# A hybrid pooling and neighbourhood-attention encoder layer: weights read from host-made blocks, keeps spread over three rounds, norms and table loads first

## The chip, the cores and the metric

The kernel runs on the 8 cores of one Trainium2 chip. Every core runs the same program on its own batch element (one prompt sequence of 8192 tokens and one sample sequence of 2048), with its own copy of the weights, and no core talks to another. The metric is the device time of the slowest core in microseconds (us).

## What is computed

```python
def _layer(x, ...):                                   # x: (S, 1024), S = 8192 or 2048
    z = rmsnorm(x, norm_mix) @ w_in                   # (S, 4096): p, q, k, v (512 each), gates 2 x 1024
    p, q, k, v, g = split(z)
    gates = sigmoid(g + b_gate)                       # g_pool, g_na
    pool_out = multiscale_pool(p, w_grp, scale) @ w_pool_proj      # windows 2, 4, 8, 16
    na_out = neighbourhood_attention(q, k, v, rpb) @ w_na_proj     # 8 rows x 16 columns, 8 heads of 64
    x = x + (g_pool * pool_out + g_na * na_out) @ w_out
    hid = square(relu(rmsnorm(x, norm_mlp) @ w_ff1))  # (S, 4096)
    return x + hid @ w_ff2
y = rmsnorm(layer(x), norm_final)                     # float32 in and out
```

## The kernel before

The 10240 tokens of a core are 20 stages of 512 tokens (`NS`). A stage is `stage_g` (gates, pool and attention projections), `stage_mid` (w_out, second norm, and K, V, P, Q for the next stages) and `stage_ff` (the MLP in two halves, with the attention of the next stage woven in: one unit of scores or values every other group of matmuls).

**Weights.** All weights are 27 used blocks (`NBLK` 28) of 128 x 4096 bf16 (1 MB): K, V, P, Q, four gate blocks `BG`, `BPP` and `BNP` (pool and attention projections), two `BWO`, and 16 MLP blocks 12 to 27. A ring `wring` of `NB` = 5 slots is filled in the order of the list `order`: `ws_release` frees a slot and `ws_fill` at once asks for the next block. In its first rounds a block is cast from the float32 input by a DMA that Pool issues (`cast_block`, L281); each such DMA reads 128 partitions x 8 rows of 512 floats (the gate blocks come as two DMAs with rows of 256 floats, the projections as 4 rows of 1024 floats, cut by the same `max_dma_last_dim`). `keep_at[b]` says in which of its uses a block is kept: then ACT's queue writes the slot to the DRAM copy `wbs` (`keep_block`, L285), and from the next use on SP loads it from there as bf16 (L440). Before, the 11 blocks outside the MLP (`BPP` has its own path through `fold`) are kept in round 0, and of the 16 MLP blocks six in round 1 and ten in round 2.

**Start.** The x tiles 0 to 5, `g1b` and half of the bias tables are loaded by SP (L1025, L314, L329); the two other quarters of the bias table go to the same two buffers in `gsc` after ACT's Exp of the first two (L334). `p_norm` of a tile is a Square with a row sum on ACT (L476), two small Pool operations (L479, L482) and one DVE operation (L489); then PE transposes (L500), the result is copied (L471 by ACT, L473 by DVE), and K (L548), V (L570), P (L607) and Q (L722) follow. V goes to DRAM (`v_store`, L580) and back in the attention's block layout (`v_gather`, L590, ten DMAs). `t_first` and `t_kind` (L355, DVE) build the attention's tables, `fold` (L1108, L1112, L1122) multiplies the grouped pool weights into `BPP`, and the attention of stage 0 (L636, L641, L647, L661, L672) runs alone, with nothing woven in. In `stage_g(0)` the hooks `g_hooks` build three more tables and store each (`t_keep`, L367), and the DMA transposes of the next x tiles (L528) are issued by SP behind these stores.

All engines run their lists in program order; every wait is a semaphore wait at the head of an instruction.

Of the kernel before, what the change touches and what calls it, by code (L numbers as in the profile page):

```python
# [6 lines left out]
F32 = mybir.dt.float32  # L7
# [151 lines left out]

def _bias_strips(rpb):  # L160
    out = np.zeros((8, 3, 16, 24, 16), np.float32)
    d = np.arange(16)[:, None] - np.arange(16)[None, :] + 15
    for o, off in enumerate(OFFS):
        ok = (d + off >= 0) & (d + off <= 30)
        for r in range(15):
            out[:, o, :, 4 + r, :] = np.where(ok[None], rpb[:, 14 - r, :][:, np.clip(d + off, 0, 30)], 0.0)
    p = np.arange(128)
    full = np.zeros((128, 24, 256), np.float32)
    for h in range(8):
        for o in range(3):  # L170
            kr, kc = (p // 16, p % 16) if o < 2 else (p % 64 // 8, p // 64 * 8 + p % 8)
            rows = 7 - kr[:, None] + np.arange(16)[None, :]
            full[:, 2 * h + o if o < 2 else 16 + h, :] = out[h, o][kc[:, None], rows].reshape(128, 256)
    return full

def build_nc(seq_lens):
# [18 lines left out]
    w_in = din("w_in", (D, 4096))  # L195
# [90 lines left out]

    def kview(w, r0, c0, ncol=512):
        return w[r0:r0 + 1024, c0:c0 + ncol].rearrange("(kc p) n -> p kc n", p=128)

    def block_srcs(b):  # L290
        v8 = lambda t: t.rearrange("p (kc n) -> p kc n", kc=8)
        if b in (BK, BV, BP, BQ):
            return [(v8, kview(w_in, 0, {BK: 1024, BV: 1536, BP: 0, BQ: 512}[b]))]
        if b in BG:
            bi = BG.index(b)
            out = []
            for br in range(2):
# [12 lines left out]
        ch, kg = (r - 4) // 2, (r - 4) % 2  # L310
        return [(v8, kview(w_ff2, (half * 2 + kg) * 1024, ch * 512))]
# [722 lines left out]
    t_load(0)  # L1034
    t_load(1)
# [18 lines left out]
    WGN, WGT = ["rl0"], ["rl1"]  # L1054
    p_norm(0)
# [4 lines left out]
    p_norm(3)  # L1060
    ws_fill(1)
# [17 lines left out]
    t_load(2)  # L1079
    t_load(3)  # L1080
# [21 lines left out]
    def fold():  # L1102
        bt = nbank()

        def fwt(e):
            ins = None
            for g in range(4):
                ins = e.transpose(out=pb16(bt, 512)[:, g * 128:(g + 1) * 128], in_=wgn[:, g, :], identity=ident[:])  # L1108
            return ins
        P.op("pe", fwt, reads=WGN + ["ident"], writes=["ps%d" % bt])  # L1110
        for g in range(4):
            P.op("dve", lambda e, g=g: e.tensor_scalar(out=wgt[:, g, :], in0=pb16(bt, 512)[:, g * 128:(g + 1) * 128],  # L1112
                                                       scalar1=psT[:, g:g + 1], scalar2=1.0 / POOL_W[g],
                                                       op0=ALU.mult, op1=ALU.mult),
                 reads=["ps%d" % bt, "psT"], writes=WGT)
        slot, wkey = ws_acquire(BPP)
        P.fence("act", ["xp2", "xp3"])
        P.fence("dve", ["xp2", "xp3"])
        for g in range(4):
            for ch in range(2):  # L1120
                b = nbank()
                P.op("pe", lambda e, g=g, ch=ch, b=b, W=wk4(slot): e.matmul(  # L1122
                    out=pb(b), lhsT=wgt[:, g, :], rhs=W[:, g, ch * 512:(ch + 1) * 512], start=True, stop=True),
                    reads=WGT + [wkey], writes=["ps%d" % b])
                evac_copy(xn2f[:, g * 1024 + ch * 512:g * 1024 + (ch + 1) * 512], pb(b), reads=["ps%d" % b], writes=["xn2T"])
        ws_release(slot)
    fold()
# [87 lines left out]
```

How the kernel before makes its waits and increments, by code:

```python
    def replay(self, name, e):  # L127
        for waits, fn, sem, amount in self.eng[name]["ops"]:
            for (s, v) in waits:
                e.wait_ge(s, v)
            ins = fn(e)
            if ins is not None:
                ins.then_inc(sem, amount)
```

## Time and profile before

| | us |
|---|---|
| profiled execution, device time | 4362.81 |
| its span, slowest core (core 2) | 4361.3 |
| spans of the 8 cores | 4341.5 to 4361.3 |
| runs shown (two) | 4361.07 and 5128.07, median 4744.57 |
| PE busy | 4195.4 (96% of the span) |
| DVE, ACT, POOL busy | 1993.1, 1346.7, 491.3 |

A profile line names a source line (L548), the engine, the operation, the tile written and the tiles read, how often (x), and the busy time or the idle time before it with the releaser, that is, what ended the wait. PE's matmuls are the bulk: a warm one with 512 columns takes about 0.216 us of PE time. "DMA share" is the mean busy share of the core's 16 DMA engines; above 1 means that the records of packets of different queues overlap. q0 is Pool's queue (casts), q1 SP's, q10 ACT's (keeps); a "packet" is one descriptor.

### The profile page before, as it was taken

Reading aid. Unit: us, or ns where it says so; the run is one execution under the profiler, and the core shown is the slowest. Engines: PE = TensorE matmul, PEld = TensorE weight load, DVE = VectorE, ACT = ScalarE, POOL = GpSimd, SP = SyncE. Lnnn points to the kernel's source line nnn. Section 1 sums busy time; section 2 is a strip of 40 time slices with the busy share of each in tenths; the row PEclk is TensorE's granted clock in tenths of the full one; section 3 lists DMA queues with packets and bytes.
Section 4 is the critical chain, followed back from the end, with each engine's and each line's share of the span. In section 5 each row is a group of like instructions: output and inputs, shape, how many; then the busy total and the mean of one; then the engine's idle time right before and its main releaser. Section 6 shows DMA issues by size and latency. Waiting matters only on the chain.

```text
span 4361.3 us, 66924 instructions; the slowest of 8 cores (4341.5 to 4361.3 us)
## 1 busy us (share of the span) xinstructions
PE 4195.4 (96%) x24124; PEld 1960.0 (45%) x24124; DVE 1993.1 (46%) x2962; ACT 1346.7 (31%) x2076; POOL 491.3 (11%) x620
## 2 busy tenths in 40 slices
PE   5699989999999999999999999999999999999999
PEld 2344444444444444444444444444444444444444
DVE  3544444444444444444444444444445444445443
ACT  2323232233233333333333233333323232333321
POOL 1021211010101111010202010101010101010000
PEclk9799999999999999999999999999999999999999
DMA  9998988855564646464646464646556565545443
GB/s 204 218 180 204 175 212 193 223 189 188 175 193 169 189 170 207 158 209 151 213 155 204 153 213 160 204 169 190 178 197 190 181 208 180 193 166 201 154 171 119
DMA packets 275996, 807.66 MB, mean 185 GB/s; under 512 B 94424, under 2 KB 173272, under 8 KB 206296
## 3 DMA queue, kind: packets, MB, share of 16 engines
q1 hardware_dynamic: 211672, 717.23, 50.2%
q0 software_dynamic: 59968, 56.79, 10.0%
q10 hardware_dynamic: 4032, 29.36, 1.9%
q8 instruction: 198, 3.24, 0.3%
q14 instruction: 126, 1.03, 0.1%
HBM read 751.92 MB, written 88.78 MB: 193 GB/s over the span
## 4 chain that ended last, share of the span: by engine, by line
PE 89%; DMA 6%; issue 2%; DVE 1%; SPq 1%; ACT 1%; POOL 0%; ACTq 0%; DVEq 0%; POOLq 0%
PE psum L983 25%; PE psum L956 24%; PE psum L820 12%; PE psum L894 6%; PE psum L840 6%; PE psum L548 3%; PE psum L570 3%; PE psum L607 3%; PE psum L722 3%; PE psum L636 2%; DMA wring<-w_ff 2%; PE psum L661 2%; DMA vd<-vst 1%; DMA vtok<-vd 1%; PE psum L500 1%
## 5 line engine op out<-in xcount | busy, mean ns | idle before, releaser
L983 PE MATMUL psum<-wring,arena 128*128 128x512 bf16 x5120 | 1161.2, 380 | 17.7 <-DMA wring<-w_ff 17.7
L956 PE MATMUL psum<-xn2T,wring 128*128 128x512 bf16 x5120 | 1164.6, 381 | 3.5 <-DMA wring<-w_ff 2.5
L983 PEld LDWEIGHTS psum<-wring,arena 128*128 128x128 bf16 x5120 | 478.6, 98 | 569.3 <-issue 24.2
L963 DVE TENSOR_TENSOR arena<-rl 128x512 bf16<-128x512 f32 x640 | 473.9, 742 | 568.8 <-ACT rl L961 567.5
L956 PEld LDWEIGHTS psum<-xn2T,wring 128*128 128x128 bf16 x5120 | 479.9, 98 | 558.1 <-issue 14.8
L961 ACT ACTIVATE rl<-psum 128x512 f32<-128x512 f32 x640 | 382.1, 597 | 753.8 <-PE psum L956 590.0
L820 PE MATMUL psum<-xnT,wring 128*128 128x512 bf16 x2560 | 607.0, 380 | 0.0
L641 ACT ACTIVATE pTs<-psum 128x1024 bf16<-128x1024 f32 x320 | 327.4, 1024 | 835.2 <-PE psum L636 797.9
L988 DVE TENSOR_TENSOR xr<-psum,xr 128x512 f32<-128x512 f32 x320 | 221.3, 691 | 630.5 <-PE psum L983 628.4
L479 POOL TENSOR_SCALAR var<-ssq 128x1 f32<-128x1 f32 x240 | 65.8, 274 | 3227.6 <-ACT xs L476 3222.5
L825 ACT ACTIVATE gsc<-psum,hbT 128x512 f32<-128x512 f32 x320 | 219.0, 685 | 569.8 <-PE psum L820 535.2
L820 PEld LDWEIGHTS psum<-xnT,wring 128*128 128x128 bf16 x2560 | 251.0, 98 | 303.5 <-issue 3.0
L647 DVE TENSOR_TENSOR pTs<-pTs,tab 128x1024 bf16<-128x1024 bf16 x320 | 241.9, 756 | 203.3 <-ACT pTs L641 203.3
L844 DVE SCALAR_TENSOR_TENSOR gsc<-gsc,psum 128x512 f32<-128x512 f32 x320 | 215.7, 686 | 258.4 <-ACT gsc L825 167.2
L894 PE MATMUL psum<-wring,arena 128*128 128x512 bf16 x1280 | 281.5, 381 | 7.1 <-DMA wring<-wbs 4.7
L476 ACT ACTIVATE xs<-xr 128x1024 bf16<-128x1024 f32 x160 | 168.4, 1053 | 330.1 <-DVE xr L899 198.1
L482 POOL TENSOR_TENSOR rstd<-var,nhalf 128x1 f32<-128x1 f32 x240 | 197.3, 822 | 35.6 <-POOL var L479 0.2
L894 PEld LDWEIGHTS psum<-wring,arena 128*128 128x128 bf16 x1280 | 125.4, 98 | 160.3 <-issue 11.1
L840 PE MATMUL psum<-arena,wring 128*128 128x512 bf16 x640 | 164.2, 379 | 14.9 <-ACT gsc L825 14.9
L489 DVE SCALAR_TENSOR_TENSOR xs<-xr,rstd,g2b 128x1024 bf16<-128x1024 f32 x80 | 102.7, 1284 | 161.1 <-POOL rstd L482 154.1
L661 PEld LDWEIGHTS psum<-vtok,pTs 128*128 128x128 bf16 x2560 | 122.3, 99 | 109.4 <-issue 42.0
L840 PE MATMUL psum<-arena,xn2T 128*128 128x512 bf16 x640 | 165.6, 381 | 4.2 <-DVE gsc L844 4.2
(87 smaller groups left out, 2785.1 us busy)
## 6 DMA issues: line engine op xcount, KB each, us to landing
wring<-wbs SPq DMA_DIRECT2D x487, 1024.0 KB, 6.1
wring<-w_ff POOLq DMA_DIRECT2D x42, 1024.0 KB, 20.9
xr<-x SPq DMA_DIRECT2D x80, 512.0 KB, 6.8
y<-xr SPq DMA_DIRECT2D x80, 512.0 KB, 3.2
xa<-x SPq DMA_DIRECT2D x76, 512.0 KB, 8.1
wbs<-wring ACTq DMA_DIRECT2D x27, 1024.0 KB, 11.3
xn2T<-wbs SPq DMA_DIRECT2D x19, 1024.0 KB, 8.6
vd<-vst SPq DMA_DIRECT2D x19, 520.0 KB, 9.1
```

Of the source, the lines that this page charges most:

```text
L641: P.op("act", lambda e: e.activation(out=pTs[:, pslot, :].rearrange("p (x h q) -> p h x q", h=2, q=128), in_=psum[:, pair * 512:pair * 512 ...
L647: P.op("dve", lambda e: e.tensor_tensor(out=pv_, in0=pv_, in1=tab[:, :, v0:v0 + 2, 2 * m:2 * m + 2, :].rearrange("p r v h q -> p r v (h q) ...
L820: ins = e.matmul(out=pb2(b), lhsT=WG[:, k, col0:col0 + 128], rhs=xn(u0, k), start=(k == 0), stop=(k == 7))
L825: P.op("act", lambda e, b=b, br=br, gb_=gb_, bcol=bcol: e.activation(out=tg[:, br, gb_, :], in_=pb(b), func=AF.Tanh, bias=hbT[:, bcol:bcol ...
L840: ins = e.matmul(out=pb(b2), lhsT=Wp[:, k, m * 128:(m + 1) * 128], rhs=src[:, k, :], start=(k == 0), stop=(k == 3))
L844: P.op("dve", lambda e, b2=b2, br=br, gb_=gb_: e.scalar_tensor_tensor(out=ug[:, br, :], in0=tg[:, br, gb_, :], scalar=1.0, in1=pb(b2), op0 ...
L894: ins = e.matmul(out=pb(b), lhsT=mT[:, k, tl * 128:(tl + 1) * 128], rhs=W[:, k, :], start=(k == 0), stop=(k == 7))
L956: ins = e.matmul(out=pb(b), lhsT=W[:, k, c4 * 128:(c4 + 1) * 128], rhs=xn2T[:, k, :], start=(k == 0), stop=(k == 7))
L961: P.op("act", lambda e, b=b, rs_=rs_: e.activation(out=rl[:, rs_, :], in_=pb(b), func=AF.Relu), reads=["ps%d" % b], writes=["rl%d" % rs_])
L963: P.op("dve", lambda e, rs_=rs_, hc=hc: e.tensor_tensor(out=hidT[:, hc, :], in0=rl[:, rs_, :], in1=rl[:, rs_, :], op=ALU.mult), reads=["rl ...
L983: ins = e.matmul(out=pb(b), lhsT=hidT[:, kg * 8 + k, tl * 128:(tl + 1) * 128], rhs=W[:, k, :], start=(kg == 0 and k == 0), stop=(kg == 1 a ...
L988: P.op("dve", lambda e, b=b, xv=xv: e.tensor_tensor(out=xv, in0=pb(b), in1=xv, op=ALU.add), reads=["ps%d" % b, "xr%d" % tl], writes=["xr%d ...
```

## The change

1. The host lays the weights out as `wblk`, 28 blocks of 128 x 4096 float32, in the order in which a ring slot holds them. A cast is one DMA that reads whole rows of 16 KB per partition, which `max_dma_last_dim=8192` cuts in two pieces of 2048 floats.
2. `keep_at` spreads the keeps: of the MLP blocks four in round 0, eight in round 1, four in round 2; `BNP`, `BG[1]`, `BWO[0]` in round 1, `BG[3]` and `BWO[1]` in round 2. That makes 32 MLP casts (42 before) and 19 others (12 before, four of them as two DMAs).
3. The squares and the small Pool operations of the x tiles 0 to 3 stand ahead of all transposes, those of tiles 4 and 5 ahead of the third cast; their unused output goes to `arena`, not to `xs`.
4. All four quarters of the bias table are loaded at the start, into four buffers (two in `arena`).
5. The transposes and scalings of the grouped pool weights stand ahead of `t_first`, and `fold` right behind the Q projection, ahead of `t_kind(2)`.

```diff
+def _weight_blocks(w_in, w_pp, w_np, w_out, w_ff1, w_ff2):
+    out = np.zeros((NBLK, 128, 4096), np.float32)
+
+    def put(b, w):
+        out[b] = w.reshape(-1, 128, w.shape[1]).transpose(1, 0, 2).reshape(128, 4096)
...
     def cast_block(dst, b, wkey):
-        for i, (vf, src) in enumerate(block_srcs(b)):
-            P.op("pool", lambda e, vf=vf, src=src: e.dma_start(out=vf(dst), in_=src, max_dma_last_dim=8192),
-                 writes=[wkey], dsem=wkey, joined=i > 0)
+        P.op("pool", lambda e: e.dma_start(out=dst, in_=wblk[b], max_dma_last_dim=8192), writes=[wkey], dsem=wkey)
...
-    T4 = (GSC[0:3], GSC[3:6])
+    T4 = (GSC[0:3], GSC[3:6], HID[0:6], HID[6:12])
+    T4V = [gsc[:, 0:1536], gsc[:, 1536:3072], arena[:, 0:3072].bitcast(F32), arena[:, 3072:6144].bitcast(F32)]
...
     keep_at = {b: 0 for b in range(NBLK)}
+    keep_at.update({BNP: 1, BG[1]: 1, BG[3]: 2, BWO[0]: 1, BWO[1]: 2})
     for n_ in range(16):
-        keep_at[12 + n_] = 1 if n_ % 3 == 0 else 2
+        keep_at[12 + n_] = (0, 1, 2, 1)[n_ % 4]
...
-    def rms_rstd(src, srckey, col, jslot):
-        P.op("act", lambda e: e.activation(out=xs[:, jslot, :], in_=src, func=AF.Square, scale=1.0 / 32,
+    def rms_rstd(src, srckey, col, jslot, junk=None):
+        sq, sqkey = junk or (xs[:, jslot, :], "xs%d" % jslot)
+        P.op("act", lambda e: e.activation(out=sq, in_=src, func=AF.Square, scale=1.0 / 32,
                                            accum_out=ssq[:, col:col + 1]),
-             reads=[srckey], writes=["ssq%d" % col, "xs%d" % jslot])
+             reads=[srckey], writes=["ssq%d" % col, sqkey])
...
-    t_load(0)
-    t_load(1)
+    for i in range(4):
+        t_load(i)
...
     def p_norm(j):
-        norm_prep(xp[j], XPK[j], j % 2, g1b, "g1b", j % 2)
+        norm_apply(xp[j], XPK[j], j, g1b, "g1b", j % 2)
...
+    for j in range(4):
+        rms_rstd(xp[j], XPK[j], j, 0, (arena[:, 8192:9216], "oT"))
     p_norm(0)
     p_norm(1)
     a_tr(0, True)
     p_norm(2)
     a_tr(1, True)
     p_norm(3)
+    for j in (4, 5):
+        rms_rstd(xp[j], XPK[j], j, 0, (arena[:, 8192:9216], "oT"))
     ws_fill(1)
...
     t_exp(0)
     t_exp(1)
-    t_load(2)
-    t_load(3)
...
+    fold_weights()
     t_first()
     q_proj(0)
+    fold()
     t_kind(2)
     t_keep(2)
...
-    fold()
     reserved.update((2, 3))
```

How it moves instructions, at three places. First Pool's list at the start, behind the norms of x tile 3 (`var`, `rstd` are the small operations of a tile; the casts write `wring`); before:

```order
L482 TENSOR_TENSOR rstd<-var,nhalf 128x1
L281 DMA wring<-w_in 128x8x512
L1062 DMA rl<-w_pool_grp 128x4x128
L281 DMA wring<-w_in 128x8x512
L281 DMA wring<-w_pool_proj 128x4x1024
L479 TENSOR_SCALAR var<-ssq 128x1
```

and of the change:

```order
L474 TENSOR_TENSOR rstd<-var,nhalf 128x1
L297 DMA wring<-wblk 128x2x2048
L1089 DMA rl<-w_pool_grp 128x4x128
L297 DMA wring<-wblk 128x2x2048 x7
L471 TENSOR_SCALAR var<-ssq 128x1
```

Before, the first row is tile 3's and the last belongs to tile 4; in the change the first row is tile 5's, and no operation of the six first tiles stands behind a cast other than the first two.

Second SP's list at the start, from the loads of x tiles 4 and 5 (to `pTs`) to the stores of V (`vd`); before:

```order
L1025 DMA pTs<-x0 128x1024 x2
L329 DMA gsc<-rpb 128x1536 x2
L314 DMA psT<-pool_scale 128x4
L314 DMA mrow<-c_mrow 128x64
L314 DMA mcol<-c_mcol 128x96
L314 DMA bgT<-b_gate 128x16
L314 DMA pfac<-c_fac 128x48
L1044 DMA vd<-vst 128x2x520 x2
L514 DMA xa<-x0 128x1024 x2
L329 DMA gsc<-rpb 128x1536 x2
L580 DMA vd<-vst 128x2x520
L580 DMA vd<-vst 128x4x520
```

and of the change:

```order
L1020 DMA pTs<-x0 128x1024 x2
L319 DMA gsc<-rpb 128x1536 x2
L319 DMA arena<-rpb 128x1536 x2
L303 DMA psT<-pool_scale 128x4
L303 DMA mrow<-c_mrow 128x64
L303 DMA mcol<-c_mcol 128x96
L303 DMA bgT<-b_gate 128x16
L303 DMA pfac<-c_fac 128x48
L1039 DMA vd<-vst 128x2x520 x2
L509 DMA xa<-x0 128x1024 x2
L575 DMA vd<-vst 128x2x520
L575 DMA vd<-vst 128x4x520
```

The two later table loads have moved from just ahead of the V stores to just behind the x tiles.

Third DVE's list between the copies of P and the first table product of the attention (`tab` rows are table products, `rl` the pool weights, `xn2T` the folded block); before:

```order
L473 CAST pTb<-psum 128x512 x2
L355 TENSOR_TENSOR tab<-xr 64x1024 x4
L355 TENSOR_TENSOR tab<-xr 32x1024 x4
L473 CAST qh<-psum 128x512 x2
L355 TENSOR_TENSOR tab<-xr,arena 128x1024 x6
L1099 TENSOR_SCALAR hbT<-bgT 128x16
L1112 TENSOR_SCALAR rl<-psum,psT 128x128 x4
L473 CAST xn2T<-psum 128x512 x4
L747 MEMSET pTb 128x4x8
```

and of the change:

```order
L464 CAST pTb<-psum 128x512 x2
L1054 TENSOR_SCALAR rl<-psum,psT 128x128 x4
L345 TENSOR_TENSOR tab<-xr 64x1024 x4
L345 TENSOR_TENSOR tab<-xr 32x1024 x4
L464 CAST qh<-psum 128x512 x2
L464 CAST xn2T<-psum 128x512 x4
L345 TENSOR_TENSOR tab<-xr,arena 128x1024 x6
L1126 TENSOR_SCALAR hbT<-bgT 128x16
L742 MEMSET pTb 128x4x8
```

The scalings now stand ahead of both sets of table products, and the copies of the folded block ahead of the second set.

## Rows read from the trace of the kernel before

**Rows 1.** Windows: span, busy us (instructions) of PE to POOL, PE clock, DMA share, GB/s.
```profile
0.00:150.00 150.00, 77.14 (x546) 42.26 (x547) 66.10 (x116) 44.35 (x59) 19.57 (x32) 0.79 1.02 200
150.00:250.00 100.00, 79.81 (x365) 35.40 (x364) 46.97 (x67) 24.71 (x42) 11.22 (x20) 0.89 0.97 234
250.00:450.00 200.00, 197.33 (x1149) 91.86 (x1148) 96.80 (x135) 63.09 (x97) 35.48 (x42) 1.00 0.94 182
450.00:620.00 170.00, 152.10 (x912) 70.34 (x910) 68.93 (x102) 46.60 (x71) 26.52 (x29) 0.95 0.97 182
620.00:830.00 210.00, 196.28 (x1110) 90.51 (x1109) 93.58 (x132) 60.05 (x93) 28.68 (x31) 0.96 0.91 215
830.00:3300.00 2470.00, 2459.32 (x14232) 1148.54 (x14231) 1138.65 (x1708) 792.24 (x1228) 271.49 (x336) 1.00 0.56 184
```

**Rows 2.** Timeline of PE, start: start us, us, instructions, [idle before <-releaser].
```profile
30.23 9.94 PE L548 MATMUL psum<-xnT,wring 128*128 128x512 bf16 x32 [14.97 <-DMA wring<-w_in]
49.45 1.01 PE L500 MATMUL psum<-ident,xs 128*128 128x128 bf16 x8 [8.39 <-DVE xs L489]
53.29 8.66 PE L548 MATMUL psum<-xnT,wring 128*128 128x512 bf16 x32 [0.94 <-DVE xnT L473]
85.24 7.07 PE L722 MATMUL psum<-xnT,wring 128*128 128x512 bf16 x32 [2.53 <-ACT pTb L471]
102.80 3.57 PE L1122 MATMUL psum<-wring,rl 128*128 128x512 bf16 x8 [10.27 <-DVE rl L1112]
115.06 0.60 PE L661 MATMUL psum<-vtok,pTs 128*128 128x65 bf16 x8 [4.51 <-DMA vtok<-vd]
187.01 1.87 PE L840 MATMUL psum<-arena,xn2T 128*128 128x512 bf16 x4 [4.19 <-DVE gsc L844]
212.53 5.79 PE L570 MATMUL psum<-wring,xnT 128*128 128x512 bf16 x16 [15.43 <-ACT gsc L825]
```

**Rows 3.** Timeline of POOL at the start: third, fourth and fifth cast, tile 4.
```profile
17.56 0.96 POOL L281 DMA_DIRECT2D wring<-w_in  x1
30.21 0.90 POOL L281 DMA_DIRECT2D wring<-w_in  x1 [10.93 <-issue]
46.09 0.75 POOL L281 DMA_DIRECT2D wring<-w_pool_proj  x1 [14.97 <-issue]
46.91 0.22 POOL L479 TENSOR_SCALAR var<-ssq 128x1 f32<-128x1 f32 x1
```

**Rows 4.** Timeline of SP's queue: later table loads, V stores, V gathers.
```profile
68.23 1.70 SPq L329 DMA_DIRECT2D gsc<-rpb  x2
70.17 3.40 SPq L580 DMA_DIRECT2D vd<-vst  x2
89.08 20.34 SPq L590 DMA_DIRECT2D vtok<-vd  x10
```

**Rows 5.** Chain that ended last: start us, us, what.
```profile
73.19 30.40 DMA vd<-vst
105.76 9.16 DMA vtok<-vd
168.09 13.41 DMA tabd<-tab
193.85 16.73 DMA xnT<-xs
```

**Rows 6.** DMA view, 500 to 540 us: queue, packets, MB, share of 16 engines.
```profile
q0 software_dynamic: 5091, 5.13, 95.2%
q10 hardware_dynamic: 288, 2.10, 13.4%
```

**Rows 7.** DMA view, 107 to 112 us (casts of half gate blocks alone).
```profile
q0 software_dynamic: 1022, 0.52, 100.9%
```

**Rows 8.** DMA view, 10 to 19 us (x loads beside the first casts).
```profile
q1 hardware_dynamic: 515, 1.91, 62.5%
q0 software_dynamic: 511, 0.52, 42.2%
```

**Rows 9.** Timeline of PE: MLP blocks in stage 0, waits in stages 1 and 2.
```profile
299.61 3.63 PE L983 MATMUL psum<-wring,arena 128*128 128x512 bf16 x16
303.07 0.40 PE L661 MATMUL psum<-vtok,pTs 128*128 128x65 bf16 x8
303.31 3.62 PE L983 MATMUL psum<-wring,arena 128*128 128x512 bf16 x16
306.86 0.40 PE L636 MATMUL psum<-qh,kT 64*128 64x128 bf16 x8
307.19 3.63 PE L983 MATMUL psum<-wring,arena 128*128 128x512 bf16 x16
...
478.47 0.60 PE L661 MATMUL psum<-vtok,pTs 128*128 128x65 bf16 x8 [5.52 <-DMA vtok<-vd]
597.72 2.72 PE L983 MATMUL psum<-wring,arena 128*128 128x512 bf16 x6 [10.04 <-DMA wring<-w_ff]
708.14 0.60 PE L661 MATMUL psum<-vtok,pTs 128*128 128x65 bf16 x8 [5.12 <-DMA vtok<-vd]
```

**Rows 10.** Waits of PE over the span: us in total, times, longest.
```profile
PE psum L983 <- DMA wring<-w_ff: 17.7, 3, 10.0
PE psum L956 <- DMA wring<-w_ff: 2.5, 1, 2.5
```

More of the change, by code:

```diff
@@ L158, in _table_masks @@
     return row, col
+def _weight_blocks(w_in, w_pp, w_np, w_out, w_ff1, w_ff2):
+    out = np.zeros((NBLK, 128, 4096), np.float32)
+    def put(b, w):
+        out[b] = w.reshape(-1, 128, w.shape[1]).transpose(1, 0, 2).reshape(128, 4096)
+    for b, c0 in ((BK, 1024), (BV, 1536), (BP, 0), (BQ, 512)):
+        put(b, w_in[:, c0:c0 + 512])
+    for i, b in enumerate(BG):
+        put(b, np.concatenate([w_in[:, 2048 + br * 1024 + i * 256:2304 + br * 1024 + i * 256] for br in range(2)], axis=1))
+    put(BPP, w_pp)
+    put(BNP, w_np)
+    for i, b in enumerate(BWO):
+        put(b, w_out[:, i * 512:i * 512 + 512])
+    for half in range(2):
+        for i in range(4):
+            put(12 + half * 8 + i, w_ff1[:, (half * 4 + i) * 512:(half * 4 + i + 1) * 512])
+        for ch in range(2):
+            for kg in range(2):
+                r0 = (half * 2 + kg) * 1024
+                put(16 + half * 8 + ch * 2 + kg, w_ff2[r0:r0 + 1024, ch * 512:ch * 512 + 512])
+    return out
 def _bias_strips(rpb):
@@ L194, in build_nc @@
     norm_mix = din("norm_mix", (D,))
-    w_in = din("w_in", (D, 4096))
+    wblk = din("wblk", (NBLK, 128, 4096))
     b_gate = din("b_gate", (128, 16))
@@ L487, in norm_prep, with norm_apply @@
         rms_rstd(src, srckey, col, xsslot)
+        norm_apply(src, srckey, col, gb, gkey, xsslot)
+    def norm_apply(src, srckey, col, gb, gkey, xsslot):
         xsv = xs[:, xsslot, :]
@@ L1033, in build_nc @@
             load(g1b[:], norm_mix.partition_broadcast(128), "g1b")
-    t_load(0)
-    t_load(1)
+    for i in range(4):
+        t_load(i)
     load(psT[:], pool_scale, "psT")
@@ L1046, in build_nc, with fold_weights, fwt, fold @@
              reads=VST[0:2], writes=["vd%d" % (0 if c0 == 0 else NS)], dsem="vz%d" % c0)
+    def fold_weights():
+        bt = nbank()
+        def fwt(e):
+            ins = None
+            for g in range(4):
+                ins = e.transpose(out=pb16(bt, 512)[:, g * 128:(g + 1) * 128], in_=wgn[:, g, :], identity=ident[:])
+            return ins
+        P.op("pe", fwt, reads=WGN + ["ident"], writes=["ps%d" % bt])
+        for g in range(4):
+            P.op("dve", lambda e, g=g: e.tensor_scalar(out=wgt[:, g, :], in0=pb16(bt, 512)[:, g * 128:(g + 1) * 128],
+                                                       scalar1=psT[:, g:g + 1], scalar2=1.0 / POOL_W[g],
+                                                       op0=ALU.mult, op1=ALU.mult),
+                 reads=["ps%d" % bt, "psT"], writes=WGT)
+    def fold():
+        slot, wkey = ws_acquire(BPP)
+        P.fence("act", ["xp2", "xp3"])
+        P.fence("dve", ["xp2", "xp3"])
+        for g in range(4):
+            for ch in range(2):
+                b = nbank()
+                P.op("pe", lambda e, g=g, ch=ch, b=b, W=wk4(slot): e.matmul(
+                    out=pb(b), lhsT=wgt[:, g, :], rhs=W[:, g, ch * 512:(ch + 1) * 512], start=True, stop=True),
+                    reads=WGT + [wkey], writes=["ps%d" % b])
+                evac_copy(xn2f[:, g * 1024 + ch * 512:g * 1024 + (ch + 1) * 512], pb(b), reads=["ps%d" % b], writes=["xn2T"])
+        ws_release(slot)
     def p_norm(j):
-        norm_prep(xp[j], XPK[j], j % 2, g1b, "g1b", j % 2)
+        norm_apply(xp[j], XPK[j], j, g1b, "g1b", j % 2)
     wgn = rl[:, 0, 0:256].bitcast(BF16).rearrange("p (g d) -> p g d", g=4)
@@ L1100, in build_nc @@
          reads=["bgT"], writes=["hbT"])
[L1102 to L1126, printed above, removed]
-    fold()
     reserved.update((2, 3))
```

44 lines of the change are left out of this document (8 added, 36 removed).

## Prediction

> **What bounds the kernel now.** I read the windows first. PE is the bound: from 830 to 3300 us it is busy 2459.32 of 2470 us while the DMA engines are at 0.56 [rows 1], so nothing that this change does can help there: no matmul is added or removed. What it can reach is PE's idle time ahead of 830 us: 150 − 77.14 = 72.9 us up to 150, 20.2 up to 250, 17.9 in 450 to 620, 13.7 in 620 to 830 [rows 1]. In all these windows the DMA share is 0.91 or more. The timeline of PE says what each wait was: K's weights 14.97 us, the norm of x tile 4 8.39, the folded pool weights 10.27, V back from DRAM 4.51, and in stage 0's gates 4.19 and 15.43 [rows 2]; in stages 1 and 2 the MLP casts, 17.7 + 2.5 = 20.2 us [rows 10], and V twice, 5.52 + 5.12 = 10.6 us [rows 9]. The waits that follow late (after 830 us) the change does not touch.
>
> **What a cast costs.** Between 500 and 540 us 5091 descriptors of 2 KB (read) took 95.2% of 16 engines [rows 6]: 0.952 x 40 x 16 / 5091 = 0.120 us each, and 64 per engine make 7.66 us a block. The half gate blocks' descriptors read 1 KB: 1.009 x 5 x 16 / 1022 = 0.079 us [rows 7], 128 per engine, 10.1 us a block. A line through both is 0.038 us fixed and 0.041 us per KB read, so a descriptor of 8 KB should take 0.366 us; 16 per engine make **5.9 us a block**. Bounds: 7.66 us (no gain from length), and 4.8 us if it went like the keeps, whose 288 descriptors took 0.134 x 40 x 16 / 288 = 0.298 us [rows 6]. I take the line, since it comes from casts; [rows 6] also gives that a keep, 8 descriptors per engine, costs 2.4 us.
>
> The Trainium skill, "DMA: Bandwidth & Descriptors", Specifications, speaks against a gain: it puts the least size for line rate at 512 B, which both layouts exceed. The two rows differ from that, since by bytes alone the 1 KB descriptor would have taken 0.060 and not 0.079 us; by the page a cast would stay at 7.66 us.
>
> **Sharing.** From 10 to 19 us SP's queue finished 515 descriptors and Pool's 511 [rows 8]: the engines take them one for one. So an x row (4 KB; 0.625 x 9 x 16 / 515 = 0.175 us) now waits behind one of 0.366 us in place of 0.120. Six x tiles and `g1b` are 7 x 8 = 56 descriptors per engine, the first two casts 2 x 16 = 32: 32 x (0.366 + 0.175) + 24 x 0.175 = 21.5 us, so with some 2 us of issue and landing tile 3 lands near 21 and tile 5 near 24 us. K's block lands by 12. Weights no longer hold K back, x does.
>
> **Start, term by term.** In the change ACT squares four tiles ahead of the first copy, so K starts at 21 + about 3.5 (square, copy, transposes) = 24.5 instead of 30.23. K's first half takes 9.94 [rows 2]. Between it and the second half at 53.29 [rows 2] lay 13.1 us, of which 8.39 were the wait for tile 4's norm: Pool sat "issue" for 10.93 and 14.97 us at its fourth and fifth casts, and tile 4's operation stood behind them at 46.91 [rows 3]. It now stands ahead of the third cast, and 4.7 us are left: second half at 39, 14 us earlier. V and P follow unbroken; the 2.53 at 85.24 was ACT waiting for the later table loads, which are now early. Q then starts at 68.5 (85.24 before), and `fold` follows at 75.5 with its weights scaled, where 10.27 us were lost: it ends by 80 (106.4 before). Up to here it is 27 us. Then V is late: its second store is issued at about 59 (73.19 before). It took 30.40 us [rows 5], behind two table loads of 0.75 MB in the same queue [rows 4], and then alternating with casts and keeps. Without the loads, and with longer but fewer cast descriptors, I take 17 us (bounds 10 and 30), then about 17 for the gathers, whose ten issues alone took 20.34 us [rows 4] and of which half must follow the store. First values at **93 instead of 115.06: −22 us**, bounds −34 (only PE's own chain holds) and −8 (30 us store). Pool's freed "issue" time costs nothing, since casts queue in one order anyway. The third cast, now behind tile 5's norm at about 27 us, lands near 37, P needs it at 59: covered; uncovered it would cost the difference one for one. The six products of `t_kind(2)` stay ahead of the first attention product on DVE as before: nothing.
>
> **Stage 0's gates.** The 15.43 us at 212.53 are ACT's squares behind SP's transposes (16.73 us), these behind a table store (13.41) [rows 5]. Both are DMA times under load; five keeps of 1 MB leave round 0's G and mid stages, and each cast takes a quarter less engine time. Of the 19.6 us I take **−6**, bounds 0 and −14.
>
> **MLP casts.** Six casts back to back at 7.66 us meet a PE that uses a block every 7.6 us (299.61 to 307.19, 32 matmuls and two pieces of attention [rows 9]), with keeps on top: hence the 20.2 us. In round 1 twelve casts replace sixteen, at 5.9 us: 71 us in place of 123 of engine time. In round 2 four replace ten. **−17**, bounds −5 and −20.
>
> **Added work.** Seven more casts outside the MLP, in stages 1 and 2, 5.9 us of engine time each against about 2.4 us for a load (8 descriptors of 8 KB per engine at the keeps' 0.298 us); they lie in gate and mid stages with slack in the DMA queues and 4 blocks ahead. Nothing; bound +4. Four MLP keeps enter round 0 (2.4 us of engine time each), hidden by a PE that lost only 2.7 us from 250 to 450 [rows 1]. The V waits of stages 1 and 2: fewer bytes in the way, longer descriptors in the way: 0, bounds −10 and +12.
>
> **Sum**: 22 + 6 + 17 = 45 us. The profiled execution's span is 4361.3 and its time 4362.81, so the span goes to 4316 and the time to **4318 us**. The median shown, 4744.57, is the middle of two runs, 4361.07 and 5128.07; the profiled execution agrees with the first, the forecast is for such a run.
>
> **Rivals.**
> (A) *The layout does nothing for the engines*: a cast stays at 7.66 us (the page's rule above; the gate blocks still gain). For it: only two sizes measured. Then order alone works: the wait for tile 4 (8.4), part of the table loads' 10 us, 12 in all; 2 in the gates; 5 in the MLP from fewer casts in round 1. 19 us: 4344 us. Chance 0.14.
> (B) *All waits ahead of 830 us shrink to their floor*: 34 + 14 + 20 + 10 = 78 us: 4285. For it: DMA share is near 1 wherever PE waits, against it the gathers' issue time. Chance 0.10.
> (C) *Small rows starve, slower than before*. A V store is 32 rows per engine of 1040 B, the gathers of a block 32 more; one for one behind casts each row waits 0.366 − 0.120 = 0.246 us more, 15.7 us in each stage in which q0 never runs empty. In stages 0, 1, 2 that is 47 us more before PE's values, and half of it eats the start's gain. It decides if q0 is busy through all stores: then −45 + 47 + 10 = +12: 4375. For it: casts queue 5 deep now that Pool does not sit; against it: q0's total work falls. Chance 0.08.
> My forecast, 4292 to 4340: 0.68.
>
> **Numbers.** The likeliest is 4318. A range of 4290 to 4350 holds the forecast, (A) and a part of (B)'s neighbourhood. Under 2% (87 us) this kernel's measurement cannot tell a change from none, and 87 us need more than (B): faster 0.05. Slower by 2% needs 4448, far beyond (C): 0.03. Same: 0.92.
>
> **What would show it.** K starts at 22 to 27 us and its second half under 15 us later (the order works); Pool without "issue" waits; q0's time per 8 KB descriptor near 0.37 us ((A) has 0.48); V's second store under 20 us; first L661 at 85 to 101; no wait over 3 us for a cast in stages 1 and 2. Waits for `vtok` over 10 us in stages 1 and 2 would speak for (C). The prediction is wrong if PE's busy time changes or if new waits come after 830 us.

## The result and the profile after

| | before | changed |
|---|---|---|
| device time, median of all runs | 4745.21 us (12 runs) | 4495.02 us (13 runs) |
| lowest | 4356.92 | 4373.25 |
| ratio of the times, 95% interval | 1 | 1.0041 [1.0023, 1.0059] |
| profiled execution, span | 4361.3 | 4369.0 |

The medians of all runs can't be compared: in most executions of either kernel the cores of a die run at a lower clock, and all ratios and waits here leave these cores out. The changed kernel is 0.4% slower, about 18 us. The forecast was 4318 us, with a range of 4290 to 4350; the profiled execution took 4370.54 us.

Each profile below is that of one core, and the cores differ. The slowest cores of the two profiles lie 7.7 us apart, the medians of the two dies 15.5 and 14.8 us (4349.7 and 4349.2 before, 4365.2 and 4364.0 changed): the slowest core before was an outlier. So what is added up from these two cores comes to less than 18 us. Where it matters, the spread over the eight cores is given.

The windows of the changed kernel, with the columns of [rows 1]:

```profile
0.00:150.00 150.00, 70.54 (x476) 37.66 (x476) 60.34 (x104) 40.92 (x55) 13.62 (x28) 0.77 0.87 186
150.00:250.00 100.00, 80.17 (x400) 36.53 (x398) 49.87 (x74) 25.27 (x40) 11.67 (x20) 0.86 0.74 195
250.00:450.00 200.00, 181.34 (x1061) 84.17 (x1059) 82.43 (x122) 54.98 (x84) 30.22 (x35) 0.97 0.92 184
450.00:620.00 170.00, 153.91 (x907) 71.33 (x908) 68.62 (x106) 49.98 (x76) 23.93 (x28) 0.95 0.94 207
620.00:830.00 210.00, 205.11 (x1176) 95.12 (x1175) 93.80 (x143) 66.66 (x104) 27.26 (x34) 0.99 0.80 218
830.00:3300.00 2470.00, 2459.30 (x14240) 1148.88 (x14237) 1138.39 (x1705) 789.75 (x1222) 270.29 (x336) 1.00 0.57 184
```

After 830 us nothing moved (2459.30 against 2459.32 us busy). PE's idle time rose by 6.6 us up to 150 and by 16.0 us from 250 to 450, and fell by 1.8 and 8.8 us in the two windows after that. The timeline of PE names the waits:

```profile
25.33 8.63 PE L543 MATMUL psum<-xnT,wring 128*128 128x512 bf16 x32 [7.28 <-ACT xnT L462]
...
40.26 9.69 PE L543 MATMUL psum<-xnT,wring 128*128 128x512 bf16 x32 [0.94 <-DVE xnT L464]
...
76.84 10.21 PE L602 MATMUL psum<-xnT,wring 128*128 128x256 bf16 x48 [10.46 <-ACT vst L462]
...
125.38 0.60 PE L656 MATMUL psum<-vtok,pTs 128*128 128x65 bf16 x8 [22.23 <-DMA vtok<-vd]
...
195.44 1.56 PE L835 MATMUL psum<-arena,xn2T 128*128 128x512 bf16 x4 [2.68 <-DVE gsc L839]
...
218.70 5.79 PE L565 MATMUL psum<-wring,xnT 128*128 128x512 bf16 x16 [12.78 <-ACT gsc L820]
...
284.74 0.60 PE L656 MATMUL psum<-vtok,pTs 128*128 128x65 bf16 x8 [15.07 <-DMA vtok<-vd]
...
461.26 5.66 PE L565 MATMUL psum<-wring,xnT 128*128 128x512 bf16 x16 [14.07 <-ACT gsc L820]
...
515.58 0.40 PE L656 MATMUL psum<-vtok,pTs 128*128 128x65 bf16 x8 [3.33 <-DMA vtok<-vd]
...
699.71 5.30 PE L565 MATMUL psum<-wring,xnT 128*128 128x512 bf16 x16 [3.25 <-DMA xnT<-xs]
```

K's second half starts 13 us earlier than before (53.29 in [rows 2]), and yet the first product with V comes 10.3 us later (115.06 there). No MLP block is waited for any more (20.2 us in [rows 10]). In their place stand 15.07 us for V in stage 0 (6.70 to 16.56 over the cores), where before PE lost 1.46 us and not to V:

```profile
264.33 0.40 PE L661 MATMUL psum<-vtok,pTs 128*128 128x65 bf16 x8 [1.46 <-DVE pTs L647]
```

and 14.07 us in stage 1's gates (14.07 to 25.89 over the cores), where there was no wait. SP's queue at the start:

```profile
27.27 14.38 SPq L1039 DMA_DIRECT2D vd<-vst  x2
...
76.94 1.53 SPq L575 DMA_DIRECT2D vd<-vst  x2
```

and DVE's timeline from K's copies to V's:

```profile
53.02 0.56 DVE L331 TENSOR_TENSOR xr<-mrow,mcol 128x384 bf16<-128x384 f32 x1 [8.10 <-DMA mcol<-c_mcol]
...
75.92 0.10 DVE L1106 MEMSET vst<- 128x48 bf16 x1 [13.74 <-DMA vd<-vst]
76.12 1.89 DVE L464 CAST vst<-psum 128x512 bf16<-128x512 f32 x3
```

DVE first waits for the small table `mcol`, behind four table loads, and then 13.74 us for the two stores of zeros (L1039), rows of 1040 B that SP issued from 27 us on and that landed at 76. V's copies, and its stores, come only then. The second of these, in the chain that ended last, takes longer than the 30.40 us of [rows 5] (over the cores 26.9 to 36.7 us, before 19.6 to 30.4). The first line is the zeros':

```profile
28.79 46.84 DMA vd<-vst
...
78.10 36.68 DMA vd<-vst
...
116.14 9.10 DMA vtok<-vd
```

The DMA view from 10 to 22 us (columns of [rows 8]) shows how the engines share:

```profile
q0 software_dynamic: 342, 1.34, 71.2%
q1 hardware_dynamic: 340, 1.23, 30.3%
```

342 descriptors against 340: one for one, as in [rows 8], but now Pool's takes 0.712 x 12 x 16 / 342 = 0.400 us. From 500 to 540 us it is 0.647 x 40 x 16 / 996 = 0.416 us:

```profile
q0 software_dynamic: 996, 3.84, 64.7%
```

### The profile page after: what moved, and what is told of

Its sections match the earlier page's. It is cut to its first block, busy times and chain, and to the rows that moved or that the text cites. A ratio compares the mean times of both kernels' runs of the same rounds, so it can differ in the third digit from the quotient of the medians.

```text
span 4369.0 us, 66917 instructions; the slowest of 8 cores (4357.4 to 4369.0 us)
## 1 busy us (share of the span) xinstructions
PE 4191.0 (96%) x24124; PEld 1958.3 (45%) x24124; DVE 1979.8 (45%) x2962; ACT 1348.1 (31%) x2076; POOL 476.8 (11%) x613
## 4 chain that ended last, share of the span: by engine, by line
PE 89%; DMA 6%; SPq 2%; DVE 1%; issue 1%; ACT 1%; POOL 0%; DVEq 0%; ACTq 0%; POOLq 0%
PE psum L978 26%; PE psum L951 25%; PE psum L815 11%; PE psum L889 6%; PE psum L835 6%; PE psum L717 3%; PE psum L543 3%; DMA vd<-vst 3%; PE psum L602 3%; PE psum L565 3%; PE psum L631 2%; PE psum L656 2%; DMA xnT<-xs 1%; SPq L523 1%; DMA vtok<-vd 1%
## 5 line engine op out<-in xcount | busy, mean ns | idle before, releaser
L656 PE MATMUL psum<-vtok,pTs 128*128 128x65 bf16 x2560 | 133.2, 196 | 55.0 <-DMA vtok<-vd 40.6
L565 PE MATMUL psum<-wring,xnT 128*128 128x512 bf16 x640 | 152.0, 393 | 32.7 <-ACT gsc L820 26.9
```

Of the source, the lines that this page charges most:

```text
L565: ins = e.matmul(out=pb(b), lhsT=xnT[:, k, col:col + 128], rhs=W[:, k, :], start=(k == 0), stop=(k == 7))
L656: ins = e.matmul(out=pb(bo, ocol, ocol + 65), lhsT=pTs[:, pslot, base:base + 128], rhs=vtok[:, ks, cb, h, :], start=(i == 0), stop=(i == 3))
```

## The experiments

The theories after the result: **C**, long cast descriptors starve whatever small transfers stand beside them (V's zeros, store and gathers, and the transposes); **S**, the start's loss is an order of SP's queue, small loads behind 3 MB of tables; **K**, the new keeps put casts where transposes are waited for. All ratios are to the kernel before.

### Small loads first

```diff
-    for i in range(4):
-        t_load(i)
     load(psT[:], pool_scale, "psT")
     load(mrow[:], c_mrow, "mrow")
     load(mcol[:], c_mcol, "mcol")
     load(bgT[:], b_gate, "bgT")
     load(pfac[:], c_fac, "pfac")
+    for i in range(4):
+        t_load(i)
```

> The changed kernel with the five small loads (psT, mrow, mcol, bgT, pfac) issued by SP ahead of the four table loads. Theory S (start): the small loads stand behind 3 MB of table loads; mcol lands at 53 us, DVE's masks wait 8.1 us for it, and K's copies, V and its store stand behind the masks. Then mcol lands before 40 us, V's second store is issued near 62 us in place of 76.9, the first L656 runs at 108 to 116 us in place of 125.4, and the time falls by 9 to 15 us. Rival C (long cast descriptors starve the small rows): the store is issued earlier but lands as late as before; the first L656 stays above 120 us and the time moves by less than 4 us.

Measured: ratio 1.0039 [1.0023, 1.0055], as the changed kernel. V's stores are issued from 58.83 us in place of 76.94, which is where the prediction had them, and PE is ready for V 10 us earlier; but the first value comes at 124.53:

```profile
124.53 0.60 PE L656 MATMUL psum<-vtok,pTs 128*128 128x65 bf16 x8 [31.19 <-DMA vtok<-vd]
```

```profile
59.99 40.98 DMA vd<-vst
...
102.33 22.07 DMA vtok<-vd
```

The second store took 40.98 us and landed at 100.97, 14 us ahead of the changed kernel's; then the last gather took 22.07 us in place of 9.10, and V was back no earlier (first values over the cores at 122.99 to 125.91, in the changed kernel at 123.16 to 125.44). So S is true of the issue and worth nothing alone. What holds V up lies behind the issue, as C has it; that it is the length of the casts' descriptors, the mixed lengths below show.

### Short pieces

```diff
-        P.op("pool", lambda e: e.dma_start(out=dst, in_=wblk[b], max_dma_last_dim=8192), writes=[wkey], dsem=wkey)
+        P.op("pool", lambda e: e.dma_start(out=dst, in_=wblk[b], max_dma_last_dim=2048), writes=[wkey], dsem=wkey)
```

> The changed kernel with casts cut in pieces of 512 floats (2 KB read, 1 KB written) from the same blocks of whole rows; nothing else moved. Theory C: small rows no longer wait behind 8 KB descriptors, so V's second store takes about 25 us in place of 36.7, and the waits of 15.1 us (V, at 285 us) and 14.1 us (transposes, at 461 us) fall to under 5 us each; in return q0's descriptors cost about 0.12 us each (7.7 us a block) and PE waits 5 to 20 us for casts. Rival L (row locality, not descriptor length, makes a cast cheap): q0's descriptors cost 0.10 us or less (6.4 us a block) and no wait for casts comes back. Time within 10 us of the changed kernel by both, below it by L.

Measured: ratio 0.9999 [0.9983, 1.0014], 0.4% or 18 us below the changed kernel, where at most 10 were expected. V's second store took 18.4 us, the first value comes at 111.71, PE's wait at V in stage 0 is 1.42 us, the transposes' 5.49. In return weights are waited for, 24.6 us in all, more than the 20 expected:

```profile
111.71 0.60 PE L656 MATMUL psum<-vtok,pTs 128*128 128x65 bf16 x8 [8.26 <-DMA vtok<-vd]
...
429.86 4.97 PE L565 MATMUL psum<-wring,xnT 128*128 128x512 bf16 x16 [5.49 <-ACT gsc L820]
...
596.84 3.18 PE L978 MATMUL psum<-wring,arena 128*128 128x512 bf16 x7 [11.39 <-DMA wring<-wblk]
...
669.18 1.86 PE L889 MATMUL psum<-wring,arena 128*128 128x512 bf16 x4 [10.09 <-DMA wring<-wblk]
```

At the start the gain is V's earlier issue, from 64.50 us in place of 76.94: `mcol` and the zeros, small transfers too, were no longer late. From there to the landing of the last gather it took 47.1 us, hardly less than the changed kernel's 48.3, as the quicker store was followed by a slower gather:

```profile
88.15 23.43 DMA vtok<-vd
```

The DMA view from 500 to 540 us:

```profile
q0 software_dynamic: 3538, 3.56, 66.7%
```

0.667 x 40 x 16 / 3538 = 0.1207 us a piece, against 0.120 before from rows scattered over the matrix. Rows that lie together in DRAM gained nothing here; the cheaper cast comes from the length of its pieces. The rival L is out.

### The keeps as before

```diff
-    keep_at.update({BNP: 1, BG[1]: 1, BG[3]: 2, BWO[0]: 1, BWO[1]: 2})
     for n_ in range(16):
-        keep_at[12 + n_] = (0, 1, 2, 1)[n_ % 4]
+        keep_at[12 + n_] = 1 if n_ % 3 == 0 else 2
```

> The changed kernel with the keeps as before: 11 blocks kept in round 0, MLP six in round 1 and ten in round 2, so no cast outside the MLP after round 0. Theory K: the 14.1 us wait at 461 us (transposes behind casts of BNP and the gates in stage 1) is due to the casts that the new schedule puts there; it falls under 2 us, and the V wait at 285 us stays. The MLP casts (42 again) at 6.7 us a block are not late by more than 5 us in sum. Time 6 to 14 us below the changed kernel. Rival: the wait there is due to something else (the x loads), it stays, and the keeps added in stage 0 add 3 to 6 us.

Measured: ratio 1.0009 [0.9995, 1.0023], 0.3% below the changed kernel (14 us, as expected). The wait in stage 1's gates is gone, on all eight cores. In the changed kernel it is ACT that waits for the transposes, with PE behind it:

```profile
457.66 1.06 ACT L468 ACTIVATE xs<-xa 128x1024 bf16<-128x1024 f32 x1 [20.79 <-DMA xnT<-xs]
```

SP's queue there, of the kernel before, the changed kernel and this one:

```profile
404.71 8.09 SPq L528 DMA_TRANSPOSE xnT<-xs  x2
```

```profile
423.20 26.32 SPq L523 DMA_TRANSPOSE xnT<-xs  x2
```

```profile
429.61 7.18 SPq L522 DMA_TRANSPOSE xnT<-xs  x2
```

In the last two the casts are long; only in the changed kernel are there casts beside the transposes (445 descriptors of Pool's queue from 423 to 450 us, none from 404 to 420 before and from 425 to 440 here). K holds, and the length counts too: with the same keeps and 2 KB pieces the wait was 5.49 us. But V of stage 1, which had 3.33 us, now waits 16.16, since all MLP blocks are cast there again; V of stage 0 waits 11.90. No MLP cast is waited for: 42 of them are in time with long pieces.

### The layout alone

The kernel before with `_weight_blocks` and the new `cast_block` (first two hunks of the diff), nothing else.

> The kernel before with the new weight blocks and whole-row casts (8 KB descriptors) alone; order, table loads and keeps as before. Theory: the layout alone removes the 20 us of waits for MLP casts and gives some of it back as waits for V and transposes; time 0 to 15 us below the kernel before. Rival C in full: the losses at V (285 us) and at the start are due to the layout, so this kernel is as slow as the changed one or slower.

Measured: ratio 0.9999 [0.9986, 1.0012]. At the lower edge of the theory's span of 0 to 15 us, and PE's waits say where the gain went: the 20 us for MLP casts are gone, V of stages 0 and 1 waits 13.21 and 16.09 us, and the first value comes at 122.35.

```profile
282.92 0.60 PE L650 MATMUL psum<-vtok,pTs 128*128 128x65 bf16 x8 [13.21 <-DMA vtok<-vd]
...
509.86 0.60 PE L650 MATMUL psum<-vtok,pTs 128*128 128x65 bf16 x8 [16.09 <-DMA vtok<-vd]
```

One reading limits C. At the start of this kernel V's second store took 15.6 us (13.6 to 18.2 over the cores), with 8 KB pieces, and PE's 2.06 us ahead of the first value were for DVE, not for V. From 80 to 95 us, beside that store, the casts took 42.7% of the engines, where they took 69.2% beside the changed kernel's store (78 to 115 us). So how many casts are in flight counts as well as how long their pieces are. Pool's queue in those 15 us:

```profile
q0 software_dynamic: 264, 1.02, 42.7%
```

### Short pieces in combination

Four kernels, all with the small loads first. Pieces of 2 KB:

> Small loads ahead of the table loads, and casts in 2 KB pieces. With short pieces mcol was no longer late, so the theory (descriptor length sets both the late masks and the slow V store) expects the same as with short pieces alone: first L656 at 108 to 113 us, ratio to the kernel before 0.997 to 1.001. Rival (the order of SP's small loads is worth its 16 us by itself): first L656 near 100 us, ratio 0.996 or less.

Ratio 0.9989 [0.9965, 1.0013]; first value at 110.35. Both are the theory's. The first value is 1.4 us earlier than with short pieces alone, which says little: the cores of one execution lie 6 us apart in it (104.82 to 111.35 here, 106.72 to 112.34 there).

Pieces of 4 KB (`max_dma_last_dim=4096`):

> As the run before, with pieces of 1024 floats (4 KB read). The line through the sizes measured (0.120 us for 2 KB, 0.40 us for 8 KB) gives 0.21 us a piece, 6.9 us a block. Theory: between the two in everything: first L656 at 110 to 122 us, V waits of 3 to 8 us in stage 0, few waits for casts; ratio 0.998 to 1.003.

Ratio 1.0010 [0.9977, 1.0043]; first value 122.32, V's wait in stage 0 8.58, transposes 15.84, casts 8.74 and 2.12 us. From 500 to 540 us 1925 descriptors took 70.4% of the engines, 0.234 us each: 7.5 us a block, where the line had 6.9. In between, a little past the expected spans in the first value, in V's wait and in the casts', and its ratio can't be told from that of either end.

The first ten casts in 2 KB pieces, the later ones in 8 KB:

```diff
+        ncast[0] += 1
+        cut = 2048 if ncast[0] <= 10 else 8192
...
-        P.op("pool", lambda e: e.dma_start(out=dst, in_=wblk[b], max_dma_last_dim=8192), writes=[wkey], dsem=wkey)
+        P.op("pool", lambda e: e.dma_start(out=dst, in_=wblk[b], max_dma_last_dim=cut), writes=[wkey], dsem=wkey)
```

> Small loads first; the first ten casts in 2 KB pieces, all later ones in 8 KB pieces. Theory: the start's loss belongs to the length of the start's own pieces: first L656 at 108 to 113 us, while the V wait near 270 us (about 15 us) and the transposes' wait near 450 us (14 to 25 us) stay; no cast waits in the MLP. Ratio 1.000 to 1.003. Rival: the start's loss comes from the order of the norms and table loads, then the first L656 stays above 120 us.

Ratio 0.9996 [0.9974, 1.0019]. Against the first experiment this differs in the length of ten casts alone. V's second store takes 16.9 us in place of 40.98, the first value moves from 124.53 to 110.96 (105.16 to 112.16 over the cores, none of them near the 122.99 and more of that experiment), and the later losses stay:

```profile
110.96 0.60 PE L660 MATMUL psum<-vtok,pTs 128*128 128x65 bf16 x8 [5.23 <-DVE pTs L646]
...
272.35 0.60 PE L660 MATMUL psum<-vtok,pTs 128*128 128x65 bf16 x8 [16.87 <-DMA vtok<-vd]
...
457.49 5.27 PE L569 MATMUL psum<-wring,xnT 128*128 128x512 bf16 x16 [22.16 <-ACT gsc L824]
```

The store in the DMA view (KB, us from issue to landing):

```profile
vd<-vst SPq DMA_DIRECT2D x1, 520.0 KB, 16.9
```

This is the pair that shows C at the start. V is no longer what the first value waits for: the wait left is for DVE.

Pieces of 2 KB and the keeps as before:

> As the first run here (small loads first, 2 KB pieces), with the keeps as before. Everything of the change but long pieces and spread keeps. Theory K: the new keeps add waits for the transposes of stage 1 and for BWO (about 15 us in the run with short pieces) and save some in the MLP; with the old ones the waits for MLP casts of the kernel before (20 us) are back. Within 0.2% of the first run here. If it is below 0.997 the new keep schedule costs more than it gives.

Ratio 0.9984 [0.9960, 1.0007]; no wait over 1 us for V or for the transposes of stage 1, 8.12 and 9.76 us for MLP casts. The intervals of this one and of the first of the four overlap: with short pieces the two keep schedules can't be told apart in time.

### Long pieces only where nothing small is in flight

```diff
-        P.op("pool", lambda e: e.dma_start(out=dst, in_=wblk[b], max_dma_last_dim=2048), writes=[wkey], dsem=wkey)
+        P.op("pool", lambda e: e.dma_start(out=dst, in_=wblk[b], max_dma_last_dim=8192 if b >= 18 else 2048), writes=[wkey], dsem=wkey)
```

on the last kernel above. The casts of blocks 18 to 27 run in the middle and the second half of the MLP.

> Small loads first, keeps as before, casts of the MLP blocks 18 to 27 in 8 KB pieces and all others in 2 KB pieces. Theory: a long piece costs only those small transfers that are in flight beside it, and V's store, V's gathers and the transposes lie beside the casts of blocks up to 17. Then the V and transposes waits stay at 1 to 2 us after stage 0's gates, and the MLP cast waits of f4_short_small_keeps (8.1 and 9.8 us) fall under 3 us each: 10 to 18 us below it in the profile, ratio to the kernel before 0.994 to 0.997. Rival: the V waits come back (over 8 us each), because pieces queued earlier still fill the ring; ratio 0.999 or more.

Measured: ratio **0.9928** [0.9908, 0.9948], faster than either kernel and below the 0.994 to 0.997 expected. PE's waits from stage 0's MLP to stage 2, all over 1 us:

```profile
258.49 0.40 PE L655 MATMUL psum<-vtok,pTs 128*128 128x65 bf16 x8 [1.41 <-DVE pTs L641]
...
468.54 0.40 PE L655 MATMUL psum<-vtok,pTs 128*128 128x65 bf16 x8 [1.40 <-DVE pTs L641]
...
502.76 3.57 PE L977 MATMUL psum<-wring,arena 128*128 128x512 bf16 x8 [4.60 <-DMA wring<-wblk]
...
582.71 1.89 PE L977 MATMUL psum<-wring,arena 128*128 128x512 bf16 x8 [1.25 <-DMA wring<-wblk]
...
687.62 0.40 PE L655 MATMUL psum<-vtok,pTs 128*128 128x65 bf16 x8 [1.42 <-DVE pTs L641]
```

Against the kernel before, the first value comes 6.5 us earlier, the waits for casts fall by 14.3 us and those at V in stages 1 and 2 from 5.52 and 5.12 us to 1.40 and 1.42: 28.6 us together, where the ratio gives 31.

### The norms as before

The kernel with short pieces and old keeps, with the squares and small operations of the x tiles back in their old places.

> f4_short_small_keeps with the norms of the x tiles in the order of the kernel before (squares and small operations tile by tile). Theory: with 2 KB pieces Pool stands in its fourth and fifth cast again, tile 4's operation behind them, and the wait of 8.4 us ahead of K's second half is back; K's second half starts near 51 us in place of 41, and the first L660 or L655 comes 3 to 8 us later. Rival: casts set the start with 2 KB pieces anyway (there were 3 to 7 us of cast waits at V, P and fold), and the first value moves by less than 2 us.

Ratio 0.9994 [0.9978, 1.0010]; the first value comes at 116.17 in place of 110.23. Pool's timeline shows tile 4's operation behind the stalled fifth cast, and PE waits 18.73 us for it:

```profile
24.84 0.90 POOL L297 DMA_DIRECT2D wring<-wblk  x1 [5.48 <-issue]
50.96 0.87 POOL L297 DMA_DIRECT2D wring<-wblk  x1 [25.23 <-issue]
51.91 0.22 POOL L470 TENSOR_SCALAR var<-ssq 128x1 f32<-128x1 f32 x1
```

The new order of the norms is worth about 6 us at the first value (over the cores 112.94 to 118.32 against 105.62 to 112.46). The whole times (0.9994 against 0.9984) do not separate the two. The two other parts of the order, the early table loads and the early `fold`, were not taken back by themselves, and what they are worth is not known.

### Two last ones

The mixed lengths with the change's keeps:

> g1_long_mlp_tail with the change's keep schedule (19 casts outside the MLP, 32 in it). Theory K: the casts that the schedule puts beside the transposes of stage 1 and ahead of w_out cost 5 to 15 us (waits of 6.4 and 7.1 us with 2 KB pieces), and the MLP has nothing left to gain: ratio 0.995 to 0.998 to the kernel before, 10 us above g1. Rival: fewer MLP casts help still, ratio 0.993 or less.

and the mixed lengths with long pieces from block 12 on:

> g1_long_mlp_tail with 8 KB pieces from block 12 on (in place of 18): only the casts that are in flight beside V's store and gathers in stages 0 to 2 become long. Theory: V's waits come back at 270 us and 480 us (8 to 16 us each), ratio 0.997 to 0.999. Rival: g1's gain came from the cheap casts alone and V does not mind: ratio as g1, 0.993.

Neither has a ratio, so only the profiles speak. With the change's keeps PE waits 4.16 us for the transposes of stage 1 and 5.25 + 2.21 us for w_out, against 4.60 + 1.25 for the MLP in the kernel above: about 6 us more in these waits, but its start was some 2 us earlier, and which of the two is faster stays open. With long pieces from block 12 on V's waits are back, as the theory has it, at 8.91 and 14.58 us:

```profile
266.45 0.60 PE L655 MATMUL psum<-vtok,pTs 128*128 128x65 bf16 x8 [8.91 <-DMA vtok<-vd]
...
491.51 0.60 PE L655 MATMUL psum<-vtok,pTs 128*128 128x65 bf16 x8 [14.58 <-DMA vtok<-vd]
```

The main ones side by side, waits of PE in us, each on one core:

| kernel | first value at | V, stage 0 | transposes, stage 1 | V, stage 1 | weights | ratio |
|---|---|---|---|---|---|---|
| before | 115.06 | 1.46 | 0 | 5.52 | 20.2 | 1 |
| changed | 125.38 | 15.07 | 14.07 | 3.33 | under 1 | 1.0041 |
| small loads first | 124.53 | 16.53 | 25.36 | under 1 | under 1 | 1.0039 |
| 2 KB pieces | 111.71 | 1.42 | 5.49 | under 1 | 24.6 | 0.9999 |
| keeps as before | 127.46 | 11.90 | 0 | 16.16 | under 1 | 1.0009 |
| layout alone | 122.35 | 13.21 | 0 | 16.09 | under 1 | 0.9999 |
| small first, 2 KB, old keeps | 110.23 | 1.42 | 0 | 1.40 | 17.9 | 0.9984 |
| the same, 8 KB from block 18 | 108.57 | 1.41 | 0 | 1.40 | 5.9 | 0.9928 |

"Weights" are the waits for casts from 250 to 830 us. Waits of 1.4 us in a column of V were for DVE, as in the kernel before. In the transposes' column the cores of one kernel lie far apart (14.07 to 25.89 us in the changed one), so that 25.36 against 14.07 shows no difference.

## Why the prediction was wrong

**Right.** K at 24.5 (25.33 measured) and its second half at 39 (40.26). Two misses cancel in the first: x tile 3 was there at 23.0 us and not near 21, and from there to K it took 2.3 us and not 3.5. The x tiles came later than the sum of turns had them (tile 4 at 29.35, where even tile 5 was put near 24), but ahead of PE. The MLP casts: forecast −17, all 20.2 us went. Nothing moved after 830 us.

```profile
23.03 1.06 ACT L468 ACTIVATE arena<-xn2T 128x1024 bf16<-128x1024 f32 x1 [3.43 <-DMA xn2T<-x]
...
29.35 1.06 ACT L468 ACTIVATE arena<-pTs 128x1024 bf16<-128x1024 f32 x1 [4.26 <-DMA pTs<-x]
```

**Smaller than forecast.** The two waits in stage 0's gates fell from 19.6 to 15.5 us on these two cores, where 6 less were forecast; in the mean of all cores only from 18.4 to 17.2 (waits over 1 us).

**The step "V and P follow unbroken" failed**, and with it "its second store is issued at about 59". The stores were issued from 76.94, the second began at 78.10. I had followed PE, ACT and the table loads, and not what stood behind the table loads in SP's queue: the small tables and the stores of zeros, for which DVE waits (8.10 and 13.74 us) ahead of V's copies. The change moved two loads of 0.75 MB not only away from V's store but ahead of these.

**The term "I take 17 us" for V's second store failed**: 36.68 us, above its bound of 30. The bound was the store before, with two table loads ahead of it; I took it that nothing could be worse, though the same part of the prediction says that each row now stands behind a descriptor three times as long. Two experiments show this term alone: with the stores issued from 58.83 V was back as late as before, and with ten casts cut short, and nothing else, the store fell from 40.98 to 16.9 us and the first value moved by 13.6. Something like the 17 us was met where fewer casts ran beside the store (15.6 us with the layout alone), so the term wanted both the length of the casts and how many are in flight. The start's −22 us was +10.3.

**The term "Added work ... Nothing; bound +4" failed.** Of the seven more casts some lie beside the DMA transposes of stage 1's gates, whose issue took 26.32 us in SP's queue in place of 8.09, and PE waited 14.07 us in `stage_g(1)`. I priced them by engine time and slack; what they cost was the delay of a small transfer that ACT, and through it PE, waits for. With the old keeps it is gone.

**The V waits.** Those of stages 1 and 2, taken as 0, went by −2.2 and −5.1 us, within the bounds; fewer MLP blocks are cast there. Stage 0's, +13.6 us, stands in no term of the sum, as nothing was lost to V there before; only (C) had it, with 15.7. Together +6.

In sum +10 for the start, −4 for the gates, −20, +6 and +17 for the transposes (14.07 us in stage 1 and 3.25 in stage 2, where PE lost nothing over 1 us to them before): +9, which is what PE's start of the last w_out projection shows on these two cores (4215.81 before, 4225.01 after). On the other cores the transposes of stage 1 cost 16 to 26 us. Rival (C), with 4375 us and a chance of 0.08, is the one that came, by the mechanism that it names; only its places were in part others. What spoke for it was in the prediction's own arithmetic, 0.366 against 0.120 us in each turn of the engines, and I weighed it by the total work of Pool's queue, which falls, and not by who waits.

**The cast itself**: 0.400 to 0.416 us per 8 KB piece, not 0.366: 6.4 to 6.7 us a block where 5.9 were forecast. The Trainium skill, "DMA: Bandwidth & Descriptors", Specifications, has line rate from 512 B on; per byte the long piece was 13 to 17% cheaper than the 2 KB one (4 x 0.120 = 0.48 us), so the rule is not met exactly here: by it an 8 KB piece would cost 0.48 us, and the trace lies between that and my line's 0.366, nearer to the line. The same page, "Queues, rings and completion order", says that each engine goes round the queues that have work and switches between packets of descriptors. The counts of 342 against 340 agree with such turns; how many descriptors a turn has, they don't show.

## What to carry to other kernels

Where queues share the DMA engines in turns, the length of one queue's descriptors, as long as that queue is not empty, sets the delay of everybody else's small rows: cut a bulk transfer short while something small and awaited is in flight, and let it be long only where nothing is. Price a moved load by all that now stands behind it in its queue, down to the smallest, and a moved bulk transfer by who waits beside it, not by the free share of the engines. Here long pieces alone gave nothing (0.9999), all of the new order with short pieces and the old keeps nothing that stands clear of the noise (0.9984), and both together 0.7%, once the pieces were short at the start and beside V and the transposes.

## What the runs showed of the hardware

- Descriptors of two busy queues were served one for one whatever their length: 515 and 511 with 2 KB casts, 340 and 342 with 8 KB casts. A V store of 0.5 MB in rows of 1040 B took 16.9 and 18.4 us beside short casts and 36.68 and 40.98 us beside long ones, but 15.6 us beside long ones that took only 42.7% of the engines.
- A cast from rows that lie together cost the same as from scattered ones at equal length: 0.1207 and 0.120 us per 2 KB. Pieces of 4 KB took 0.234 us and of 8 KB 0.400 to 0.416.
- Pool stood 5.48 and 25.23 us in "issue" at its fourth and fifth cast with 2 KB pieces, 1024 a block, and not at all with the 256 a block of 8 KB pieces.
